# Third projection as queries, keys, values with heads' scores between its value units, and a router that takes the raw residual

**Trace summary.** The page is one execution under the profiler, slowest core; times in us unless marked ns, Lnnn a source line. Parts: engine busy times, 40 slices in busy tenths (PEclk is TensorE's granted clock), DMA queues, the critical chain, the costliest instruction groups (busy, mean ns, idle before and its releaser), DMA issues.

```text
span 1466.6 us, 20941 instructions
## 1 busy us (share of the span) xinstructions
PE 1433.7 (98%) x7725; PEld 1229.7 (84%) x7725; DVE 1125.2 (77%) x868; ACT 963.0 (66%) x878; POOL 113.9 (8%) x99
## 2 busy tenths in 40 slices
PE   9999999999999999999999999999999999999996
PEld 8888999999987788888888888888888888888885
DVE  5574555556393598888888889888888888888886
ACT  6374443446273577777777777777777777777774
POOL 4340000000000110020002002002002000000100
PEclk9999999999998899999999999999999999999999
DMA  9422865555412499999999999999999999999992
GB/s 341 175 85 88 224 197 173 185 187 172 144 63 87 156 378 370 361 370 394 395 354 395 388 351 388 395 371 376 393 371 368 394 385 354 395 388 346 392 395 119
DMA packets 205562, 434.90 MB, mean 297 GB/s; under 512 B 8160, under 2 KB 53344, under 8 KB 205520
## 3 DMA queue, kind: packets, MB, share of 16 engines
q1 hardware_dynamic: 198176, 418.01, 78.4%
q0 software_dynamic: 3904, 14.42, 3.1%
q10 hardware_dynamic: 3440, 1.91, 0.7%
HBM read 426.98 MB, written 7.34 MB: 296 GB/s over the span
## 4 chain that ended last, share of the span: by engine, by line
PE 93%; DVE 4%; ACT 2%; issue 1%; DMA 0%; DVEq 0%; ACTq 0%
PE banks L1357 29%; PE banks L1359 29%; PE banks L1358 29%; PE banks L1736 2%; PE banks L1576 1%; DVE w_lo L840 1%; ACT arena L610 1%; PE banks L1564 0%; PE banks L1702 0%; PE banks L1505 0%; DVE xn L853 0%; ACT arena L621 0%; DVE arena L1037 0%; PE banks L1372 0%; PE banks L1439 0%
## 5 line engine op out<-in xcount | busy, mean ns | idle before, releaser
L840 DVE TENSOR_TENSOR w_lo<-raw,w_hi 128x2048 fp32r<-128x2048 f32 (+1 forms) x396 | 904.6, 2293 | 229.3 <-ACT w_hi L460 227.3
L460 ACT CAST w_hi<-raw 128x2048 fp32r<-128x2048 f32 (+1 forms) x396 | 756.9, 1912 | 247.5 <-PE banks L1359 240.3
L1357 PE MATMUL banks<-w_hi,t_hi 128*128 128x512 f32 (+2 forms) x1088 | 417.3, 384 | 3.7 <-DVE w_lo L897 1.3
L1358 PE MATMUL banks<-w_hi,t_lo 128*128 128x512 f32 (+2 forms) x1088 | 412.1, 379 | 0.0
L1359 PE MATMUL banks<-w_lo,t_hi 128*128 128x512 f32 (+2 forms) x1088 | 411.9, 379 | 0.0
L1357 PEld LDWEIGHTS banks<-w_hi,t_hi 128*128 128x128 f32 x1088 | 206.3, 190 | 41.4 <-DVE w_lo L897 1.7
L1359 PEld LDWEIGHTS banks<-w_lo,t_hi 128*128 128x128 f32 x1088 | 206.0, 189 | 38.1
L1358 PEld LDWEIGHTS banks<-w_hi,t_lo 128*128 128x128 f32 x1088 | 206.4, 190 | 36.5 <-issue 0.2
L1357 PE MATMUL banks<-w_hi,h_hi 128*128 128x512 f32 x536 | 209.7, 391 | 0.7 <-DVE w_lo L840 0.7
L1359 PE MATMUL banks<-w_lo,h_hi 128*128 128x512 f32 x536 | 208.9, 390 | 0.0
L1358 PE MATMUL banks<-w_hi,h_lo 128*128 128x512 f32 x536 | 208.7, 389 | 0.0
(11 more groups left out here) (252 smaller groups left out, 954.1 us busy)
## 6 DMA issues: line engine op xcount, KB each, us to landing
raw<-in_moe_w_gate SPq DMA_DIRECT2D x112, 1024.0 KB, 7.9
raw<-in_moe_w_up SPq DMA_DIRECT2D x112, 1024.0 KB, 8.0
raw<-in_moe_w_down SPq DMA_DIRECT2D x112, 1024.0 KB, 7.9
raw<-in_na_w_qkv SPq DMA_DIRECT2D x12, 1024.0 KB, 5.2
raw<-in_ffn_w_gate SPq DMA_DIRECT2D x11, 1024.0 KB, 5.6
raw<-in_ffn_w_up SPq DMA_DIRECT2D x11, 1024.0 KB, 5.3
raw<-in_ffn_w_down SPq DMA_DIRECT2D x11, 1024.0 KB, 4.9
raw<-in_w_in_e SPq DMA_DIRECT2D x6, 1024.0 KB, 18.3
```

The source lines that it names most:

```text
L460: act.copy(w_hi[:, u.part, 0:n], raw[:, u.raw, 0:n]).then_inc(hi_done, 1)
L840: dve.tensor_tensor(w_lo[:, u.part, 0:n], raw[:, u.raw, 0:n], w_hi[:, u.part, 0:n].bitcast(F32), ALU.subtract).then_inc(lo_done, 1)
L1357: pe.matmul(out, a_hi, b_hi, start=start, stop=False)
L1358: pe.matmul(out, a_lo, b_hi, start=False, stop=False)
```

**Starting point.**

| what | value |
|---|---|
| time, median of 3 runs | 1464.47 us (1463.14 to 1468.03) |
| the profiled execution, its own time | 1468.37 us |
| its span in the trace | 1466.6 us |
| mean granted clock of TensorE | 0.99 |
| TensorE busy | 1433.7 us, 98% |
| VectorE busy | 1125.2 us, 77% |
| ScalarE busy | 963.0 us, 66% |
| HBM | 296 GB/s over the span |
| chain of work that ended last | PE 93%, DVE 4%, ACT 2%, issue 1% |

**Reference program.**

```python
# odd layer
h = rms_norm(x, ln_mix_o[j])
qc, kc, vc = jnp.split(h @ na_w_qkv[j], 3, axis=-1)          # 1024 -> 3 x 1024, 16 heads of 64
x = x + neighborhood_attention(qc, kc, vc, na_rpb[j]) @ na_w_out[j]
x = x + moe_swiglu(rms_norm(x, ln_ffn_o[j]), moe_router[j], moe_w_gate[j], moe_w_up[j], moe_w_down[j])
return rms_norm(x, ln_final)

def rms_norm(x, g):
    return x * lax.rsqrt(jnp.mean(x * x, axis=-1, keepdims=True) + NORM_EPS) * g

def moe_swiglu(x, w_router, w_gate, w_up, w_down):            # 8 experts, inner width 3584
    top_val, top_idx = lax.top_k(x @ w_router, 2)
    top_w = jax.nn.softmax(top_val, axis=-1)
    # y = sum over the two experts of a token: gate * (silu(x @ w_gate[e]) * (x @ w_up[e])) @ w_down[e]
```

**Patch.** The third projection runs as queries, keys, values. The scores of heads 0 to 5 stand between the four value units, and the lag from a head's scores to its product with the values grows from four heads to six. The last unit of the output projection runs by halves of its columns, and the residual is added and transposed by halves. The filler matmuls behind it go. The router's input is the raw residual's transpose times the gain; 1/rms is computed beside it and applied to the difference of the two top logits. The first expert's tokens are gathered from the split raw residual, and the gain is applied as they leave PSUM; the later experts' rows are x times gain, made on GpSimd. 1/rms comes by slot as a fourth column of `slots`, and scales the gate inside Silu and the up product in `gated`.

```diff
-QKV_ORDER = (0, 1, 2, 3, 8, 9, 10, 11, 4, 5, 6, 7)
-BY_HALF = (U_OUT0,)
+BY_HALF = (U_OUT0, U_OUT1)
...
@@ ScalarE
-            for n in range(16, 16 + CH):
-                softmax(n, "neighbourhood", n - 16)
-                if n >= 18:
-                    prob_out(n - 2)
...
+            softmax(16, "neighbourhood", 0)
+            softmax(17, "neighbourhood", 1)
+            qkv_out(9)
+            softmax(18, "neighbourhood", 2)
+            prob_out(16)
+            softmax(19, "neighbourhood", 3)
+            qkv_out(10)
+            prob_out(17)
+            softmax(20, "neighbourhood", 4)
+            softmax(21, "neighbourhood", 5)
+            hi(Unit(U_OUT1))
+            qkv_out(11)
+            for n in range(22, 16 + CH + 4):
+                if n < 16 + CH:
+                    softmax(n, "neighbourhood", n - 16)
+                prob_out(n - 4)
...
-            norm_stats(3, ACT.Exp)
+            warm(ACT.Sqrt)
+
             for i in range(4):
                 act.wait_ge(t_mm, 20 + i + 1)
-                act.copy(x_t[:, 2 * i:2 * i + 2, :],
-                         banks[:, i, :].rearrange("p (k s) -> p k s", k=2)).then_inc(t_hi_done, 1)
+                for k in (2 * i, 2 * i + 1):
+                    last = act.activation(x_t[:, k, :], banks[:, i, (k % 2) * SEQ:(k % 2 + 1) * SEQ], ACT.Copy,
+                                          scale=gain_t[:, 3, k:k + 1])
+                last.then_inc(t_hi_done, 1)
             for t in range(T):
-                act.copy(xn_split[0][:, t, :], xn[:, t, :]).then_inc(xn_hi_done, 1)
-            act.wait_ge(route_v, 1)
+                act.activation(part_of(5120 + D * t, D), xres[:, t, :], ACT.Square, accum_out=sums_sq[:, t:t + 1]).then_inc(ss_done, 1)
+            act.wait_ge(ms_done, 8)
+            act.activation(std[:], mean_sq[:], ACT.Sqrt).then_inc(std_done, 2)
+            warm(ACT.Exp)
+            act.wait_ge(route_v, 2)
...
-                act.activation(act_g[:], banks[:, bank, :], ACT.Silu).then_inc(silu_done, 1)
+                act.activation(act_g[:], banks[:, bank, :], ACT.Silu, scale=rs_s[:]).then_inc(silu_done, 1)
@@ VectorE
-            residual(4, U_OUT1 + 3)
-            dve.wait_ge(x_tile, X_TILES[3] + T)
-            norm_apply(3, 1)
...
+            residual_by_half(3, 4, U_OUT1 + 3)
...
+            dve.wait_ge(x_tile, X_TILES[4])
+            for t in range(T):
+                dve.tensor_copy(xn_split[0][:, t, :], xres[:, t, :]).then_inc(xn_hi_done, 1)
+            x_lo(0)
+            x_lo(1)
+            dve.wait_ge(ss_done, 8)
+            dve.tensor_scalar(mean_sq[:], sums_sq[:], 1.0 / D, EPS, ALU.mult, ALU.add).then_inc(ms_done, 2)
...
             def gated(s, bank=5):
-                dve.tensor_tensor(hid[:], act_g[:], banks[:, bank, :], ALU.mult).then_inc(hid_done, 1)
+                dve.scalar_tensor_tensor(out=hid[:], in0=banks[:, bank, :], scalar=rs_s[:], in1=act_g[:],
+                                         op0=ALU.mult, op1=ALU.mult).then_inc(hid_done, 1)
+
+            def slot_norm(v, steps):
+
+                dve.wait_ge(hid_done, steps + FFN_STEPS)
+                dve.wait_ge(idx_ready, v + 1)
+                dve.tensor_copy(rs_s[:], rs_next[:]).then_inc(rs_set, 1)
+                dve.wait_ge(rs_set, v + 1)
@@ TensorE
-            for i in range(12):
+            for i in range(8):
...
+            value_unit(0)
+            na_scores(0)
+            na_scores(1)
+            value_unit(1)
+            na_scores(2)
+            pe.wait_ge(k_scaled, 6)
+            na_scores(3)
+            turn_probs(16)
+            value_unit(2)
+            turn_probs(17)
+            na_scores(4)
+            na_scores(5)
+            value_unit(3)
+            na_scores(6)
+            turn_probs(18)
+            pe.wait_ge(proj_out, 20)
+            na_values(0)
+            turn_probs(19)
+            for n in range(7, CH + 6):
+                if n < CH:
+                    na_scores(n)
+                na_values(n - 6)
+                if n < CH + 3:
+                    turn_probs(16 + n - 3)
             transpose_xn(4, XN_ROWS["na"])
             out_proj(U_OUT1, 4)
-            keep_busy(0, GAP)
-
-
-            transpose_xn(5, XN_ROWS[3])
+            turn_x(3, 0)
             pe.wait_ge(router_in, 16)
@@ GpSimd
+            pool.wait_ge(x_tile, X_TILES[4])
+            pool.wait_ge(gain_in[3], 16)
             for t in range(T):
-                pool.wait_ge(xn_ready, XN_ROWS[3] + t + 1)
-                pool.dma_start(rows_d[t * P:(t + 1) * P, :], xn[:, t, :]).then_inc(rows_out, 16)
+                pool.tensor_tensor(xn[:, t, :], xres[:, t, :], gain_rows[1], ALU.mult).then_inc(xg_ready, 1)
```

More of the change, by code:

```diff
@@ L79 @@
 C_ID, C_TRI, C_IOTA, C_ONES = 1152, 1280, 1408, 1664
-C_TOK, C_FREE = 1792, 1798
-C_ALL = 1800
+C_TOK, C_FREE = 1792, 1800
+C_ALL = 1802
 def constants():
@@ L107, in constants @@
     c[:, C_ONES:C_ONES + P] = 1.0
-    c[:, C_TOK:C_TOK + 3 * T:3] = pos.reshape(T, P).T
-    c[:, C_TOK + 2:C_TOK + 3 * T:3] = 1.0
+    c[:, C_TOK:C_TOK + 4 * T:4] = pos.reshape(T, P).T
+    c[:, C_TOK + 2:C_TOK + 4 * T:4] = 1.0
     c[:, C_FREE] = -(SEQ + np.arange(P))
@@ L198, in trunk @@
         qc_t = [padded(w, CH // 2) for w in (qk_hi, qk_lo)]
-        kc_t = [t_hi, t_lo]
+        kc_t = [[(h_hi, h_lo)[u // 2][:, u % 2, :].rearrange("p (a s) -> p a s", a=2) for u in range(4)],
+                [kc_rest[:, u // 2, HALF * (u % 2):HALF * (u % 2) + HALF].rearrange("p (a s) -> p a s", a=2)
+                 for u in range(4)]]
         lat_t = [[heads_of(w, 3072, 1024, 2)[:, h, :] for h in range(2)]
@@ L679, in qkv_out @@
                 elif i < 8:
+                    act.wait_ge(k_scaled, 2 + i - 3)
+                    last = act.copy(kc_t[0][i - 4], k_tmp_c[:, i - 4])
+                else:
                     act.wait_ge(rstd_done, 6)
                     for t in range(T):
-                        last = act.activation(vc[:, t, 256 * (i - 4):256 * (i - 4) + 256], src[:, t, :], ACT.Copy,
+                        last = act.activation(vc[:, t, 256 * (i - 8):256 * (i - 8) + 256], src[:, t, :], ACT.Copy,
                                               scale=rstd[:, t:t + 1])
-                else:
-                    act.wait_ge(k_scaled, 2 + i - 7)
-                    last = act.copy(kc_t[0][:, 2 * (i - 8):2 * (i - 8) + 2, :], k_tmp_c[:, i - 8])
                 last.then_inc(proj_out, 1)
-            for i in range(12):
-                if i < 9:
-                    hi(Unit(U_QKV + 3 + i))
+            for i in range(9):
+                hi(Unit(U_QKV + 3 + i))
                 if i == 1:
@@ L725, in gather_hi, with first_hi @@
                              banks[:, 2 + i, :].rearrange("p (k s) -> p k s", k=4)).then_inc(gath_hi, 1)
+            def first_hi(v):
+                for i in range(2):
+                    act.wait_ge(gath_mm, v * 2 + (i + 1))
+                    for k in range(4):
+                        kk = 4 * i + k
+                        last = act.activation(t_hi[:, kk, 0:P], banks[:, 2 + i, k * P:(k + 1) * P], ACT.Copy,
+                                              scale=gain_t[:, 3, kk:kk + 1])
+                    last.then_inc(gath_hi, 1)
             def silu(u, bank=4):
                 act.wait_ge(used, u.count())
-                act.activation(act_g[:], banks[:, bank, :], ACT.Silu).then_inc(silu_done, 1)
+                act.activation(act_g[:], banks[:, bank, :], ACT.Silu, scale=rs_s[:]).then_inc(silu_done, 1)
             def hid_t_hi(s, slot=0):
@@ L826, in _ @@
                 act.nop()
-            norm_stats(4)
+            warm(ACT.Sqrt)
+            for t in range(T):
+                act.wait_ge(x_tile, X_TILES[4] + t + 1)
+                act.activation(xn[:, t, :], xres[:, t, :], ACT.Square, accum_out=sums_sq[:, t:t + 1]).then_inc(ss_done, 1)
+                act.wait_ge(ms_done, 8 + t + 1)
+                act.activation(std[:, t:t + 1], mean_sq[:, t:t + 1], ACT.Sqrt).then_inc(std_done, 1)
         @block.vector
@@ L1125, in _, with rest_keys @@
             lo(Unit(U_QKV + 2))
-            for i in range(12):
-                if i < 9:
-                    lo(Unit(U_QKV + 3 + i))
+            def rest_keys(u):
+                dve.wait_ge(proj_out, 12 + u + 1)
+                dve.tensor_tensor(kc_t[1][u], k_tmp_c[:, u], kc_t[0][u].bitcast(F32), ALU.subtract).then_inc(qk_rest, 1)
+            for i in range(8):
+                lo(Unit(U_QKV + 3 + i))
                 if i < 4:
                     rest_queries(qc_t, i, 4 + i % 4, 8 + i + 1)
-                elif i >= 8:
+                else:
                     dve.wait_ge(used, U_QKV + i + 1)
                     dve.wait_ge(row_out, 3)
-                    dve.tensor_tensor(k_tmp_c[:, i - 8], banks[:, 4 + i % 4, :].rearrange("p (a b) -> p a b", a=2),
+                    dve.tensor_tensor(k_tmp_c[:, i - 4], banks[:, 4 + i % 4, :].rearrange("p (a b) -> p a b", a=2),
```

(88 more changed lines are left out.)

48 lines of the change are left out of this document (25 added, 23 removed).

**Predicted.** TensorE was taken to bound the kernel, 98% busy and 93% of the chain of waits. From 1464.5 us, 7 for attention and 4.5 for the router were subtracted, giving 1453 us, range 1447 to 1460.

**After the run.** About level: a run takes 0.34% less time than it did.

The changed kernel took 1464.41 us (median of 20 runs, 1459.24 to 1467.57) and the kernel before, in 20 runs on the same chips, 1467.97 us (1463.10 to 1473.14). The ratio is 0.9966 with a 95% interval of 0.9954 to 0.9978: faster by 0.34%, which is 5.0 us (1467.97 x 0.0034). The two medians lie 3.6 us apart.

The account below looks back on a forecast made before the run.

Parts of the forecast that it names:

- Attention: Sixteen heads: starting VectorE and ScalarE under the projection frees at most 8 us, plus about 1.5 of key wait; 7 taken.
- the draining and an idle VectorE: Attention: some gain lost as VectorE idles during the last value units and the last heads drain in order; no separate size.
- Router: From the residual's start to the first expert's matmul, 22.5 us: an earlier router start less added costs; 4.5 us taken.
- The raw halves of the residual: Router: halves turned while the other half is multiplied let it start near 477.8 instead of 483.1, 5.3 us earlier.
- The two costs set against that: Router: gains applied in eight small steps, about 0.8 us, and the wait for 1/rms, maybe 0.5 us.
- the wait for 1/rms: Router: 1/rms, now computed beside the router's 3.7 us, may cost 0.5 us of waiting.
- Experts: Experts: one small copy for each expert and operations of the same size; no gain or loss taken.
- The way to slower: Attention's tail: half clock kept through 22 us of output projection and router adds some 22 us, 1475 us; slower: 0.04.

Follow-up runs that it names:

- the copy first: Changed kernel, but from head 6 on ScalarE copies head n-4's turned probabilities before head n's exponential; 1461.27 us, 0.9958 of the kernel before.
- the early cast: Changed kernel, but ScalarE casts the output projection's first unit before the exponentials of heads 4 and 5; 1465.21 us, 0.9963 of the kernel before.

**Why the prediction was wrong.**

The measured time, 1464.41 us, lies above the range of 1447 to 1460 us. The direction was right, the size not. The main cause is in the attention, where 7 us were forecast and 2.5 us found: the new order of ScalarE's program makes TensorE wait for its copies, which cost 3.8 us. The second is in the router, where a product on GpSimd holds up VectorE and cost 4.0 us.

11.5 us were forecast and 5.0 us measured over the runs. Between like marks of the two profiles 7.4 us were gained. The 2.4 us between 7.4 and 5.0 would fit the slow kind of start that 12 of the 20 runs of the changed kernel seem to have (last section), if the kernel before has it less often. With one profile of each that is not shown. And of the 7.4 us, 2.3 in the attention's tail and up to 2.1 at the experts' start are half clock that went away, against 1.0 us of half clock that came new. The forecast counted none of this, and without it the miss would be larger.

**Attention: 7 us forecast, 2.5 us found. This is the main miss.** The step reasoned that sixteen heads need 37 us of TensorE and took 44.9, that VectorE sets their pace, and that a start under the projection frees the difference. VectorE and ScalarE did start there (busy 7.0 and 6.1 us in 10 at 390 us, after 1.4 and 0). Two things in it failed.

First, that VectorE alone set the pace. From 410 to 440 us TensorE was busy 9.0 to 9.8 us in 10 before the change, and 2.3 of the 8 us of difference were the half clock of the last 24 value matmuls (5.03 us, and 2.69 at full). In the changed kernel VectorE stood waiting for scores for 11.8 us.

Second, that only the draining and an idle VectorE would be lost. The new ScalarE program copies the turned probabilities of head n-4 after the exponential of head n. TensorE's transpose of head n-3 needs the bank that the copy of head n-5 frees, and that copy now stands behind the exponential of head n-1, whose scores TensorE wrote just one step earlier. Before, two steps lay between. TensorE waited 5.4 us on these copies. With the copy put ahead of the exponential the waits fell to 2.6 us, but half the clock took it back (116.9 us for the stretch, 117.7 in the changed kernel, 120.2 before). With nine filler matmuls in the longest wait besides, the waits were 0.6 us, the clock stayed at full and the stretch took 112.9 us, 7.3 us under the kernel before. So the room was there, and the order of one engine's program and the clock behind the waits kept it: 3.8 us for the order (116.7 us with it and 112.9 without, both at full clock), 1.0 us for the clock (117.7 us, and 116.7 in an execution with the same order at full clock). That 7.3 is the size of the forecast is partly chance, as 2.3 of it are the clock of the tail before.

**Router: 4.5 us forecast, 2.9 us found.** The forecast went from the residual's start to the first expert. Between these two marks 1.5 us were gained (22.5 and 21.0 us); the other 1.4 us are the residual's own start, which came sooner since the output projection's last unit runs by halves. The raw halves of the residual did what was forecast and a little more: counted from the last heads' reciprocal, the router began 5.8 us sooner, where 5.3 were forecast. The two costs set against that, 0.8 and 0.5 us, leave 4.0 and not 4.5, so the sum left out the second. The term that was mis-sized is this second one, 0.5 us for the wait for 1/rms: from the router's start to the first expert the changed kernel takes 2.9 us longer (17.9 and 15.0 us). The term priced a wait of the wrong kind: VectorE casts and splits the raw residual before it reads the logits, and GpSimd multiplies the same residual by the gain at that moment. A cast took 2.85 us in place of 0.69 and a subtract 3.37 us in place of 1.22, and the logits were read 3.6 us after the router's last matmul. With the product moved behind the first gather, the stretch from the residual to the first expert fell from 21.0 to 17.0 us, and with the product left out (the later experts then work on as many other rows) to 16.1 us. The Trainium skill, page "SBUF — State Buffer", section "Who interferes with whom", says that GpSimd shares VectorE's second pair of ports, that a cast can enter a mode that takes this pair, that whoever issues first then has it for the whole instruction, and that a VectorE instruction with two SBUF inputs contends with a GpSimd instruction that reads SBUF. The trace agrees: the first cast, begun before the product, took 0.69 us; the second ended 0.6 us after GpSimd's first product of 2.8 us, and the first subtract 1.1 us after the second product.

**Experts: nothing forecast, 2.1 us found.** Before, the first 6 us of the experts ran at half the clock, now none; the wait and the lower clock ahead of them ended sooner. A cost of scaling by 1/rms in the gate and up products does not show, as four kernels that have it and start at full clock took 955.4 us and the kernel before 957.5, but no run has the scaling alone.

**The way to slower** (half the clock through the output projection, 1475 us) did not come. The clock did fall at the attention's end, and rose again by 457 us, as the output projection began.

**The base.** The kernel before took 1464.5 us in three runs and 1468.0 us in twenty, so 3.5 of the 11.4 us between the forecast (1453) and the measured time (1464.4) come from the base, a low sample, and not from the change.

**What to carry to other kernels.**

When work is interleaved more deeply, write down for each buffer how many steps lie between the instruction that frees it and the one that needs it, through the program order of the engine in between: here one step less cost 3.8 us, and moving one line gave it back once the clock stayed at full. Before a product is put on GpSimd because it is idle, look at what VectorE does at that moment; here 5.6 us of GpSimd work cost 4.0 to 4.9 us between the residual and the first expert, and moved elsewhere it cost the experts something again. Before idle time is put down to one engine's pace, take out what the lower clock cost: here it was 2.3 of 8 us. After waits are taken away, read the granted clock behind the ones that are left, since a gain in idle time can be lost there whole.

**What the runs showed of the hardware that was not expected.**

The first 30 us come in two kinds, with the same instructions. The granted clock and the matmuls of TensorE in the changed kernel, and then in the one with the copy first:

```profile
10.00:12.00 2.00, 2.00 (x17) 1.00 1.10 354
16.00:18.00 2.00, 0.48 (x4) 1.00 1.08 376
20.00:22.00 2.00, 2.00 (x12) 0.50 1.04 368
```

```profile
10.00:12.00 2.00, 2.00 (x14) 0.64 1.10 353
16.00:18.00 2.00, 1.93 (x18) 1.00 1.06 369
20.00:22.00 2.00, 2.00 (x20) 1.00 1.05 366
```

Where TensorE ran at full speed at once (17 or 18 matmuls in 2 us), it came to a unit whose low parts were not ready, stood at 16 us, and then had half the clock, from 19.6 to 29.8 us in the changed kernel. Where it began more slowly (10 to 14 matmuls), it hardly stood and kept the clock. The dense mixer's residual began at 333.0 to 334.1 us in the three profiles of the first kind, and at 328.2 to 329.1 us in the five others, the kernel before among them. So the faster start went with a loss of about 5 us.

Kernels that are alike in this stretch show both kinds. The runs' times show them too: the 20 of the changed kernel fall into 8 between 1459.2 and 1461.5 us and 12 between 1463.8 and 1467.6, with none between; the 12 with the copy first into 7 up to 1461.4 and 5 from 1465.0; the 12 with the early cast into 5 up to 1461.5 and 7 from 1465.1. In each of these the profiled execution with the late residual is of the upper group and the one with the early residual of the lower. So the kind changes from execution to execution, and no edit that was tried sets it. Whether the change itself, which drops two loads there, makes the slow kind more frequent is open: the times of the kernel before do not fall into two groups, and it has one profile. It is why profiles were compared between marks and not by their spans, and why a difference of two medians of 3 us can be the mix of starts alone.

The collision of VectorE and GpSimd slows both: the product took 5.6 us for two beside the residual's split, 6.7 to 8.8 us beside the experts' subtracts.
